# Expert stages in 32-row units: four units side by side in TensorE's column groups

## The chip, the cores and the metric

The kernel runs on one core of a Trainium2 chip. The metric is the device time of one launch in microseconds (us). A measured time is the median of a few runs; a profiled execution gives the trace.

TensorE (PE) multiplies, VectorE (DVE), ScalarE (ACT) and GpSimd (POOL) do the other arithmetic, and SyncE (SP) only issues reads. Each engine works through its own list of instructions in order and waits on semaphores for the others. DMA queues move data between DRAM and the on-chip memory SBUF; TensorE's results lie in eight PSUM banks.

## The reference

Two blocks of a transformer follow one another, each of two layers, on 512 tokens of width 1024 in fp32. The change lies in the second block alone, in the mixture of experts (the function hier_moe) of its two layers:

```
gates = softmax over 4 groups, best group taken; in it softmax over 4 experts,
        best two taken: each token goes to 2 of 16 experts, with weight wts
a   = einsum('td,edf->tef', t, w1)          # t: 512 x 1024; w1, w3: 16 x 1024 x 256
c   = einsum('td,edf->tef', t, w3)
act = silu(a) * c * gates
y   = einsum('tef,efd->td', act, w2)        # w2: 16 x 256 x 1024
h   = layer_norm(ALPHA*h + y + y_ple)       # y_ple: gated embedding, computed beside the router
```

The reference computes all 16 experts for all tokens. The kernel computes, for each token, the two experts with a gate that isn't zero: 1024 rows (a token with an expert) in all. One expert has 3 MB of weights: 2.1 MB of way in (w1 and w3) and 1.05 MB of way out (w2).

## The kernel before

**One list per engine.** `pe_program`, `act_program` and so on write out each engine's list. Stages follow one another: attention, feed-forward, retention, feed-forward, and then twice (mixers, router, experts). `UNITS` (line 65) lists the weight units, half a MB each, in the order in which TensorE takes them; SP walks the same list in `load_unit` (line 368), a bit out of order at the experts of layer 0 (`load_order`), and waits before a read until the place in SBUF that it goes to is given back.

**Precision in three products.** A weight unit W in fp32 is split into a high part (ScalarE, a rounding copy, `hi_upto`, line 401) and a low part (W minus high, `lo_upto`, line 416; in the experts VectorE does it, elsewhere GpSimd). Activations are split in the same way. `three` (line 523) then makes three products, high x high, low x high, high x low, where a full fp32 product would be one instruction. All matrix instructions are recorded at line 104, transposes at 107, ScalarE's at 110, VectorE's subtractions and additions at 116, its plain copies at 113.

**Router (`*_route`).** After the first norm of the layer, TensorE computes the logits, VectorE finds for each token its two experts and the row each of the 1024 pairs goes to. GpSimd writes the tokens to these rows of a DRAM buffer HD by indirect DMA; the signal `placed` tells when they have landed. Beside this the gated embedding is computed (`ep` events); its last product is the last one of TensorE before the experts.

**Experts.** HD is cut into blocks of 128 rows, all of one expert. Each of the 16 experts has one block, and 7 overflow blocks stand between them (`ORDER`), whose expert VectorE has computed and SP takes from memory (`value_load`, line 152); an overflow block that isn't needed has its reads skipped (`dma_if`, line 146), but its products are made all the same: 23 blocks. A block's way in has four units, u = 0 to 3, its way out two, u = 4 and 5. The order of TensorE is written out: way in of block 0, then for each n: way in of block n+1 (in the middle of it `pe_turn_hidden`, which transposes the hidden rows of block n), the turning of the rows of block n+2 (`pe_turn_block`, eight transposes), way out of block n. Each block thus has 12 x 3 = 36 matrix instructions, 8 + 2 transposes. ScalarE reads the rows of a block from HD, splits the turned rows, applies silu and stores the result to a DRAM buffer OD. At the end GpSimd gathers for each token its two rows of OD, and the second norm follows. Nine raw places in SBUF hold weight units that are read but not yet split; two of them are free at all times, the others from points in the router onwards, so reads of the first experts run beside the router.

Lines that the prediction refers to: 104 and 107 (TensorE), 110 (ScalarE), 113 and 116 (VectorE), 146 and 152 (SP: conditional reads, values taken into registers), 143 (reads issued by ScalarE), 149 (GpSimd's indirect DMA).

Of the kernel before, what the change touches and what calls it, by code (L numbers as in the profile page):

```python
# [23 lines left out]
NBLK = (2 * S + 16 * (P - 1)) // P  # L24
NOVER = NBLK - 16
EU = 6
ORDER = (0, 1, 2, 16, 3, 4, 17, 5, 6, 18, 7, 8, 19, 9, 10, 20, 11, 12, 21, 13, 14, 22, 15)
# [29 lines left out]
def _plan():  # L57
    plan = [("att", 20), ("ff0", 66), ("ret", 64), ("ff1", 66)]
    for i in range(2):
        plan += [(f"win{i}", 14), (f"wqa{i}", 4), (f"wqk{i}", 0, 1), ("dft", 0, 1), (f"wqk{i}", 1, 2), ("dft", 1, 4),  # L60
                 ("idft", 4), (f"wout{i}", 8), (f"ple{i}", 10), (f"moe{i}", EU * NBLK)]
    return [(name, i) for name, *n in plan for i in range(*n)]
# [5 lines left out]
def _expert_units():  # L68
    order = [(0, u) for u in range(4)]
    for b in range(NBLK):  # L70
        if b + 1 < NBLK:
            order += [(b + 1, u) for u in range(4)]
        order += [(b, 4), (b, 5)]
    return order


EXPERT_UNITS = _expert_units()
# [12 lines left out]
class Engine:  # L90
# [3 lines left out]
    def __init__(self, e):  # L94
        self.e, self.met = e, {}
# [120 lines left out]
def build(nc, io, out):  # L216
    ctx = ExitStack()
    with ctx:
# [14 lines left out]
        rt_at = nc.sbuf_base  # L233
        RT = sb("RT", [P, NR], F32R)
# [7 lines left out]
        WL = sb("WL", [P, 3, UB * P], F32R)  # L242
        PRM = sb("PRM", [P, NPRM])
# [8 lines left out]
        EXI = sb("EXI", [1, 2 * NOVER], mybir.dt.int32)  # L252
        WG = sb("WG", [P, 2, 160], F32R)
        HD = nc.dram_tensor("placed_in", (NBLK * P, D), F32, kind="Internal").ap()
        OD = nc.dram_tensor("placed_out", (NBLK * P, D), F32, kind="Internal").ap()
# [27 lines left out]
        ada_in = [signal(f"l_a{z}") for z in range(12)]  # L283

# [20 lines left out]
        class Weights:  # L305
            def __init__(self):
                n = len(UNITS)
                self.raw_aps = [RAW[:, i, :] for i in range(2)] + [BF[:, 6824 + 1024 * i:7848 + 1024 * i] for i in range(3)] + [
                    XF[:, 4096:5120], XF[:, 5120:6144], BF[:, 4776:5800], BF[:, 5800:6824]]
                self.raw_in = [signal(f"l_w{i}") for i in range(9)]  # L310
                self.parts = [(WH[:, i, :], WL[:, i, :]) for i in range(3)] + [
                    (RT[:, a:a + 1024], RT[:, a + 1024:a + 2048]) for a in (13312, 15360, 16384)]
                self.moe = [name.startswith("moe") for name, i in UNITS]
                self.plain = [name in ("dft", "idft") for name, i in UNITS]
                self.raw, self.part, self.raw_before, self.part_before, self.low = [], [], [], [], []
                turn, held = [0, 0, 0], {}
                for u, (name, i) in enumerate(UNITS):
                    far = self.moe[u] and i % 9 > 1
                    r = i % 9 if far else turn[0] % 2
                    turn[0] += not far  # L320
# [4 lines left out]
                    if not self.plain[u]:  # L325
                        if self.moe[u] and i % 5 in (0, 4):
                            p = 3 + i % 5 // 4
                        elif name.startswith("win") and i == 13:
# [3 lines left out]
                        else:  # L332
                            p = turn[2] % 3
                            turn[2] += 1
# [10 lines left out]
                    self.low.append("dve" if self.moe[u] else "pool")  # L345
                self.restart()

            def restart(self):
                self.u, self.b = -1, UB
                self.high = 0  # L350
                self.next_low = {"pool": 0, "dve": 0}

            def left_at(self, u):
# [3 lines left out]
                           pe_done.value(("unit", b)) if b is not None and self.plain[b] else 0)  # L357

            def last(self, i, *places):

                return [max(u for u, (name, j) in enumerate(UNITS) if name == f"moe{i}" and self.raw[u] == r) for r in places]

            def lo_done(self, u):
                return (dve_done if self.low[u] == "dve" else pool_done).at(("lo", u))
# [3 lines left out]
        def load_unit(sp, u):  # L368
# [4 lines left out]
            if not W.moe[u]:  # L373
                src = io[name][i]
            else:
                layer = int(name[3:])
                n, q = EXPERT_UNITS[i]
                blk = ORDER[n]
                if r >= 2:
                    sp.wait_ge(*pe_done.at(("s2", layer, 15, 1)))  # L380
                if r >= 5:
                    sp.wait_ge(*dve_done.at(("y", layer, 1)))
                if r >= 7:
                    sp.wait_ge(*placed.at(("sc", layer)))
                if blk < 16:
                    src = io[name][EU * blk + q]
                else:
                    sp.wait_ge(*dve_done.at(("route", layer)))
                    if q == 0:
                        z = blk - 16  # L390
                        W.bases[blk] = (sp.value_load(EXI[0:1, z:z + 1], 0, 15 * EU),
                                        sp.value_load(EXI[0:1, NOVER + z:NOVER + z + 1], 0, 1))
                    base, used = W.bases[blk]
                    src = io[name][bass.ds(base + q, 1), :, :].rearrange("a p f -> (a p) f")
                    sp.dma_if(used, W.raw_aps[r], src).then_inc(*W.raw_in[r].done(("raw", u), by=16))
                    return
            sp.dma_start(W.raw_aps[r], src).then_inc(*W.raw_in[r].done(("raw", u), by=16))

        W.bases = {}
# [3229 lines left out]
```

## Time and profile before

| | us |
|---|---|
| median of 3 runs (lowest, highest) | 3412.84 (3407.53, 3413.18) |
| profiled execution: span | 3411.3 |
| TensorE busy | 3192.4 (94%) |
| its weight loads | 2460.6 (72%) |
| VectorE busy | 1748.1 (51%) |
| ScalarE busy | 1320.9 (39%) |
| GpSimd busy | 1226.9 (36%) |
| data moved by DMA | 417.62 MB, mean 122 GB/s |

How to read it: the span is the time of the one execution that the trace shows; no time of the host lies in it, and the page gives no other time for this execution. Busy shares are means over the whole span. In 40 equal slices of the span, 85.3 us each, TensorE is at 8 or 9 tenths almost everywhere. The DMA engines are at 4 tenths or less from the third slice on, but for the experts: slices 30 to 32 (those of layer 0) have 8, 9 and 7, slices 37 to 39 (those of layer 1 and the time before them) 6, 9 and 9.

```profile
PE   6899988999999999999999998999899899888997
PEld 4566656888888768778678886846678777367786
DVE  5655546552321732323331115565689655667994
ACT  4243325121112422222332223343389633534894
PEclk9699989999999999999999999999999999999998
DMA  5300112444432112212133332214389722136994
```

### The profile page before, as it was taken

Reading aid. Unit: us, or ns where it says so; the run is one execution under the profiler, and the core shown is the slowest. Engines: PE = TensorE matmul, PEld = TensorE weight load, DVE = VectorE, ACT = ScalarE, POOL = GpSimd, SP = SyncE. Lnnn points to the kernel's source line nnn. Section 1 sums busy time; section 2 is a strip of 40 time slices with the busy share of each in tenths; the row PEclk is TensorE's granted clock in tenths of the full one; section 3 lists DMA queues with packets and bytes.
Section 4 is the critical chain, followed back from the end, with each engine's and each line's share of the span. In section 5 each row is a group of like instructions: output and inputs, shape, how many; then the busy total and the mean of one; then the engine's idle time right before and its main releaser. Section 6 shows DMA issues by size and latency. Waiting matters only on the chain.

```text
span 3411.3 us, 38695 instructions
## 1 busy us (share of the span) xinstructions
PE 3192.4 (94%) x15348; PEld 2460.6 (72%) x15348; DVE 1748.1 (51%) x2384; ACT 1320.9 (39%) x2050; POOL 1226.9 (36%) x734
## 2 busy tenths in 40 slices
PE   6899988999999999999999998999899899888997
PEld 4566656888888768778678886846678777367786
DVE  5655546552321732323331115565689655667994
ACT  4243325121112422222332223343389633534894
POOL 2343333444443433325255554544300136342001
PEclk9699989999999999999999999999999999999998
DMA  5300112444432112212133332214389722136994
GB/s 202 105 19 25 62 68 82 159 142 144 149 116 81 56 54 65 62 44 82 48 116 99 95 97 68 75 37 132 117 292 336 270 69 69 50 101 214 409 337 150
DMA packets 119603, 417.62 MB, mean 122 GB/s; under 512 B 12928, under 2 KB 17536, under 8 KB 118528
## 3 DMA queue, kind: packets, MB, share of 16 engines
q1 hardware_dynamic: 92640, 324.05, 28.0%
q10 hardware_dynamic: 22176, 74.32, 5.9%
q0 software_dynamic: 4608, 16.78, 1.3%
q8 instruction: 122, 2.00, 0.2%
q14 instruction: 57, 0.47, 0.0%
HBM read 403.04 MB, written 46.66 MB: 132 GB/s over the span
## 4 chain that ended last, share of the span: by engine, by line
PE 76%; DVE 13%; ACT 4%; DMA 2%; issue 2%; POOL 2%; SPq 0%; ACTq 0%; DVEq 0%; POOLq 0%
PE PS L104 75%; DVE SCR L128 2%; DVE SCR L116 2%; DVE SCR L122 2%; PE PS L107 2%; ACT RT L110 1%; ACT SCR L110 1%; DVE XF L122 1%; ACT WH L110 1%; DVE XF L116 1%; DMA BF<-in_moe 1%; DVE SCR L119 1%; DVE SM L116 1%; DMA BF<-in_ada 1%; DVE BF L128 1%
## 5 line engine op out<-in xcount | busy, mean ns | idle before, releaser
L104 PE MATMUL PS<-RT,WH 128*128 128x512 f32 (+1 forms) x5728 | 1541.8, 371 | 65.0 <-DVE RT L122 26.2
L104 PEld LDWEIGHTS PS<-RT,WH 128*128 128x128 f32 x5728 | 1042.0, 192 | 309.4 <-issue 55.0
L116 POOL TENSOR_TENSOR WL<-RAW,WH 128x1024 fp32r<-128x1024 f32 x286 | 704.0, 2464 | 863.2 <-ACT WH L110 863.0
L104 PE MATMUL PS<-RT,WL 128*128 128x512 f32 (+1 forms) x2864 | 936.7, 368 | 0.0
L110 ACT ACTIVATE WH<-RAW 128x1024 fp32r<-128x1024 f32 x324 | 340.5, 1055 | 647.5 <-PE PS L104 558.5
L104 PEld LDWEIGHTS PS<-RT,WL 128*128 128x128 f32 x2864 | 499.6, 193 | 58.1
L116 POOL TENSOR_TENSOR RT<-SCR,RT 128x512 fp32r<-128x512 f32 (+2 forms) x174 | 231.2, 1335 | 467.0 <-ACT RT L110 331.3
L104 PE MATMUL PS<-WH,RT 128*128 128x256 f32 (+1 forms) x1528 | 389.2, 335 | 4.8 <-DVE RT L116 3.7
L116 DVE TENSOR_TENSOR SCR<-PS,SCR 128x256 f32<-128x256 f32 (+1 forms) x128 | 68.1, 545 | 495.3 <-PE PS L104 468.5
L104 PEld LDWEIGHTS PS<-WH,RT 128*128 128x128 f32 x1528 | 263.0, 191 | 33.2 <-DVE RT L116 5.7
L122 DVE SCALAR_TENSOR_TENSOR XF<-PS,SM,XF 128x512 f32<-128x512 f32 x240 | 150.0, 658 | 225.5 <-PE PS L104 225.3
L104 PE MATMUL PS<-BF 128*128 128x512 f32 (+2 forms) x612 | 261.3, 607 | 1.9 <-DVE SCR L116 1.9
L104 PE MATMUL PS<-WL,RT 128*128 128x256 f32 (+1 forms) x764 | 252.6, 331 | 0.0
L110 ACT ACTIVATE BF<-PS 128x512 f32<-128x512 f32 (+3 forms) x352 | 159.1, 493 | 219.4 <-PE PS L104 212.0
L110 ACT ACTIVATE SCR<-PS 128x512 f32<-128x512 f32 (+2 forms) x220 | 112.7, 515 | 334.5 <-PE PS L104 292.1
L104 PE MATMUL PS<-RT 128*128 128x512 f32 (+1 forms) x1044 | 220.0, 357 | 12.9 <-DVE RT L116 12.9
L110 ACT ACTIVATE RT<-SCR 128x512 fp32r<-128x512 f32 (+2 forms) x130 | 72.1, 572 | 348.0 <-DVE SCR L116 336.9
L104 PEld LDWEIGHTS PS<-RT 128*128 128x128 f32 x1044 | 171.0, 191 | 40.3 <-issue 11.8
L149 POOL DMA_INDIRECT BF<-placed_out,PLACE x12 | 11.3, 945 | 493.4 <-DMA placed_out<-BF 490.4
L104 PEld LDWEIGHTS PS<-BF 128*128 128x128 f32 (+2 forms) x612 | 99.6, 187 | 109.3 <-issue 84.2
L128 DVE RECIPROCAL SCR<-SCR 128x512 f32<-128x512 f32 (+2 forms) x46 | 117.2, 2548 | 83.3 <-ACT SCR L110 83.3
L104 PEld LDWEIGHTS PS<-WL,RT 128*128 128x128 f32 x764 | 146.0, 191 | 11.8
(196 smaller groups left out, 3518.5 us busy)
## 6 DMA issues: line engine op xcount, KB each, us to landing
BF<-in_moe SPq DMA_DIRECT2D x152, 512.0 KB, 5.7
RAW<-in_ff SPq DMA_DIRECT2D x132, 512.0 KB
BF<-in_ada SPq DMA_DIRECT2D x64, 512.0 KB, 4.5
RAW<-in_ret SPq DMA_DIRECT2D x64, 512.0 KB
RAW<-in_moe SPq DMA_DIRECT2D x64, 512.0 KB
XF<-in_moe SPq DMA_DIRECT2D x60, 512.0 KB, 7.1
BF<-placed_in ACTq DMA_DIRECT2D x46, 512.0 KB, 6.7
placed_out<-BF ACTq DMA_DIRECT2D x46, 512.0 KB, 7.3
```

The source lines that it names most:

```text
L104: return NOTHING if self.e is None else self.e.matmul(o, w, x, start=first, stop=last)
L107: return NOTHING if self.e is None else self.e.transpose(o, x, ident)
L110: return NOTHING if self.e is None else self.e.activation(*a, **k)
L116: return NOTHING if self.e is None else self.e.tensor_tensor(*a)
L119: return NOTHING if self.e is None else self.e.tensor_scalar(*a)
L122: return NOTHING if self.e is None else self.e.scalar_tensor_tensor(*a)
L128: return NOTHING if self.e is None else self.e.reciprocal(o, x)
L149: return NOTHING if self.e is None else self.e.indirect_dma_start(*a)
```

## The change

The 1024 rows are cut into units of 32 rows of one expert instead of blocks of 128: at most 47 units (`NUNIT`), listed by expert, those that aren't needed at the end. Four units that follow one another in the list make a block of 128 rows, so there are 12 blocks (`NQ`); the units of a block may have four different experts. The order of TensorE's stages by block (`STEPS`) is as before, with 12 blocks in place of 23.

A matrix instruction of the experts now has 32 columns of activations: column group g (of 4) of TensorE holds the turned rows of unit g of the block, and streams the weights of that unit's expert, 512 elements of each partition. The four groups of a step have different weights and write different rows of the same PSUM bank. The products are plain fp32: no high and low parts, one instruction each. A step is 2 x 4 instructions, a block has 6 steps, 48 instructions.

Weights: five places of 3 MB (`PLACES`) in one view `ALL` of SBUF hold one whole expert each. Which place and expert a unit has is computed by VectorE in the router (some 24 more small instructions), written to DRAM by SP as a table and read back into one partition; SP, TensorE, ScalarE and VectorE load the values into registers. TensorE reads the weights of group 0 straight from the place by a register address; those of groups 1 and 2 are copied by VectorE, and those of group 3 by ScalarE, to fixed places (`COPIES`) with room for two steps. The copies of step t wait for the products of step t - 2.

Reads: `sp_experts` goes through the units. For each it loads three values and issues a read of 2.1 MB (way in), and later one of 1.05 MB (way out), both skipped where the unit has the same expert as the unit before it in the list. From unit 5 on, a read of unit j waits, whether it is skipped or not, until TensorE has come to the last step (`u` = 3 for the way in, 5 for the way out) of block (j - 5) // 4. The reads of a block in order: way in of block n+1, units 0 to 3, then way out of block n, units 0 to 3. Units 2, 3 and 4 wait besides for the last product of the embedding, an event of the norm and `placed`. SP takes up the list when it has issued the reads of the embedding, and nothing of the experts is read before. In the router some buffers have moved (`LTB`, `XB`, `GOT`, `OB`).

In layer 0 the constants of the next layer (c_21) are read at the end of the expert stage instead of at the end of the router, and the first two weight units of the next layer (`win1`) wait for the last product of the experts.

The core of the diff:

```diff
-NBLK = (2 * S + 16 * (P - 1)) // P
-NOVER = NBLK - 16
-ORDER = (0, 1, 2, 16, 3, 4, 17, 5, 6, 18, 7, 8, 19, 9, 10, 20, 11, 12, 21, 13, 14, 22, 15)
+ROWS = 32
+NUNIT = (2 * S + 16 * (ROWS - 1)) // ROWS
+NQ = -(-NUNIT // 4)
+EW = 6144
+PLACES = (14336, 31400, 39680, 6144, 24576)
...
+    def registers(self, name, x, n, high):
+        if self.e is None:
+            return [0] * n
+        regs = [self.e.alloc_register(f"{name}{z}") for z in range(n)]
+        self.e.reg_load(regs if n > 1 else regs[0], x)
+        return [self.e.snap(r, min_val=0, max_val=h) for r, h in zip(regs, high)]
...
+            if (name, i) in (("win1", 0), ("win1", 1)):
+                sp.wait_ge(*pe_done.at(("eo", 0, NQ - 1, 1)))
...
             for tl in range(4):
                 t = pe.transpose(o[:, 20 * tl:20 * tl + 20], LGS[0:20, tl * P:tl * P + P], IDT[0:20, 0:20])
+                if tl < 2:
+                    t.then_inc(*(in_free, out_free)[tl].done(("first", i)))
...
+        XB = [XF[:, 4096:5120], XF[:, 5120:6144]]
+        OB = [RTX[:, 6144 + 1024 * z:7168 + 1024 * z] for z in range(2)]
+        COPIES = [[RTX[:, 14336 + 1024 * z:15360 + 1024 * z] for z in range(3)], [RTX[:, 17408:18432], RAW[:, 0, :], RAW[:, 1, :]]]
+
+        def sp_experts(sp, i):
+            sp.wait_ge(*dve_done.at(("route", i)))
+            sp.dma_start(ED, EXT[0:4 * NQ, :]).then_inc(*table_in.done(by=16))
+            sp.dma_start(EA, EXT[0:4 * NQ, 1:2]).then_inc(*table_in.done(("made", i), by=16))
+            sp.wait_ge(*table_in.at(("made", i)))
+            sp.dma_start(EXR, ED.rearrange("j c -> (j c)").unsqueeze(0)).then_inc(*table_in.done(by=16))
+            sp.dma_start(EXA, EA.rearrange("j c -> (j c)").unsqueeze(0)).then_inc(*table_in.done(("table", i), by=16))
+            sp.wait_ge(*table_in.at(("table", i)))
+            sp.wait_ge(*pe_done.at(("wo", i, 7, 0)))
+            unit = {}
+
+            def load(n, z):
+                a, size, sem = ((0, 4096, in_free), (4096, 2048, out_free))[z]
+                for j in range(4 * n, min(4 * n + 4, NUNIT)):
+                    if j == 2 and not z:
+                        sp.wait_ge(*pe_done.at(("ep", i, 7, 0)))
+                    if j == 3 and not z:
+                        sp.wait_ge(*dve_done.at(("x", ("ln2", i), 7)))
+                    if j == 4 and not z:
+                        sp.wait_ge(*placed.at(("sc", i)))
+                    c = 4 * (j % 4 * NQ + n)
+                    if not z:
+                        unit[j] = sp.registers(f"unit{i}_{j}_", EXR[:, c:c + 3], 3, (15, max(PLACES), 1))
+                    row, to, new = unit[j]
+                    if j >= len(PLACES):
+                        sp.wait_ge(*sem.at(("used", i, (j - len(PLACES)) // 4)))
+                    sp.dma_if(new, ALL[:, bass.ds(to + a, size)], io[f"moe{i}"][bass.ds(row, 1), :, a:a + size].rearrange(
+                        "a p f -> (a p) f")).then_inc(*unit_in[n][z].done((i, n, z), by=16))
+
+            load(0, 0)
+            for n in range(NQ):
+                if n + 1 < NQ:
+                    load(n + 1, 0)
+                load(n, 1)
+
+        def step_before(n, u):
+            t = STEPS.index((n, u))
+            return STEPS[t - 2] if t >= 2 else None
+
+        def copies(n, u):
+            return COPIES[STEPS.index((n, u)) % 2]
+
+        def wait_copy(eng, i, n, u):
+            if u in (0, 4):
+                eng.wait_ge(*unit_in[n][u // 4].at((i, n, u // 4)))
+            before = step_before(n, u)
+            eng.wait_ge(*pe_done.at(("step", i) + before if before else ("ep", i, 7, 0)))
+
+        def act_copy(act, i, n, u):
+            wait_copy(act, i, n, u)
+            act.activation(copies(n, u)[2], ALL[:, bass.ds(act.at[n] + 1024 * u, 1024)], ACT.Copy).then_inc(
+                *act_done.done(("cp", i, n, u)))
+
+        def dve_copy(dve, i, n, u):
+            wait_copy(dve, i, n, u)
+            for g in range(2):
+                dve.tensor_copy(copies(n, u)[g], ALL[:, bass.ds(dve.at[NQ * g + n] + 1024 * u, 1024)]).then_inc(
+                    *dve_done.done(("cp", i, n, u)))
+
+        def pe_step(pe, i, n, u, outs, x, first, last, events):
+            if u in (0, 4):
+                pe.wait_ge(*unit_in[n][u // 4].at((i, n, u // 4)))
+            pe.wait_ge(*dve_done.at(("cp", i, n, u)))
+            pe.wait_ge(*act_done.at(("cp", i, n, u)))
+            for z in range(2):
+                for g in range(4):
+                    w = copies(n, u)[g - 1][:, 512 * z:512 * z + 512] if g else ALL[:, bass.ds(pe.at[n] + 1024 * u + 512 * z, 512)]
+                    t = pe.matmul(outs[z][32 * g:32 * g + 32, :], x[z][:, 32 * g:32 * g + 32], w, first[z], last[z])
+                    if z and not g and u in (3, 5):
+                        t.then_inc(*(in_free if u == 3 else out_free).done(("used", i, n)))
+                t.then_inc(*pe_done.done(*events[z], *([("step", i, n, u)] if z else [])))
...
         def pe_way_in(pe, i, n):
...
-                for z in range(2):
-                    k = 2 * u + z
-                    events = ([("unit", W.u)] if z else []) + ([("wi", i, n)] if k == 7 else [])
-                    three(pe, o, XTP[n % 2].pair(k), [x[:, 512 * z:512 * z + 512] for x in w], k == 0, k == 7, events)
+                k = 2 * u
+                pe_step(pe, i, n, u, [o, o], [XT[n % 2][:, k, :], XT[n % 2][:, k + 1, :]], (k == 0, False), (False, k == 6),
+                        ([], [("wi", i, n)] if u == 3 else []))
...
         def pe_experts(pe, i):
+            pe.wait_ge(*table_in.at(("table", i)))
+            pe.at = pe.registers(f"at{i}_", EXA[:, 0:NQ], NQ, [max(PLACES)] * NQ)
...
         def act_experts(act, i):
+            act.wait_ge(*table_in.at(("table", i)))
+            act.at = act.registers(f"at{i}_", EXA[:, 3 * NQ:4 * NQ], NQ, [max(PLACES)] * NQ)
+            for n, u in STEPS:
+                act_copy(act, i, n, u)
+                if (n, u) == (1, 1):
+                    act_way_in(act, i, 0)
+                elif u == 1 and n >= 2:
+                    act_way_out(act, i, n - 2)
+                elif u == 3 and n:
+                    act_hidden_turned(act, i, n - 1)
+                elif u == 5 and n + 1 < NQ:
+                    act_way_in(act, i, n + 1)
+                    if n + 2 < NQ:
+                        act_turn_block(act, i, n + 2)
+            act_hidden_turned(act, i, NQ - 1)
+            act_way_out(act, i, NQ - 2)
+            act_way_out(act, i, NQ - 1)
+            if i == 0:
+                act_constants(act, "c_21", "c_a", 0, ("c_2", 1))
+                hi_upto(act, ("eo", i, NQ - 1, 1), unit_of("win1", 1))
...
         def dve_experts(dve, i):
+            dve.wait_ge(*table_in.at(("table", i)))
+            dve.at = dve.registers(f"at{i}_", EXA[:, NQ:3 * NQ], 2 * NQ, [max(PLACES)] * 2 * NQ)
+            for n, u in STEPS:
+                dve_copy(dve, i, n, u)
+                if (n, u) == (1, 1):
+                    dve_way_in(dve, i, 0)
+                elif (n, u) == (NQ - 1, 4):
+                    dve_way_in(dve, i, n)
+                elif u == 0 and n >= 2:
+                    dve_way_in(dve, i, n - 1)
```

## Rows read from the trace of the kernel before

**Rows 1.** Page: shares of the chain that ended last; a DMA queue's packets, MB, share.

```profile
PE 76%; DVE 13%; ACT 4%; DMA 2%; issue 2%; POOL 2%; SPq 0%; ACTq 0%; DVEq 0%; POOLq 0%
...
q1 hardware_dynamic: 92640, 324.05, 28.0%
```

**Rows 2.** The chain in order of time, expert stages: start us, us, what.

```profile
2471.96 5.00 PE PS L104 x22
...
2498.89 0.87 PE PS L107 x8
2499.76 5.47 PE PS L104 x24
2505.23 0.22 PE PS L107 x2
2505.45 2.77 PE PS L104 x12
...
2700.84 3.03 PE PS L104 x12
...
3119.88 5.68 PE PS L104 x25
...
3182.45 11.72 DMA XF<-in_moe
...
3352.42 3.05 PE PS L104 x12
```

**Rows 3.** Busy time by stretch: us, PE, PEld, DVE, ACT, POOL, clock, DMA share, GB/s.

```profile
2500.00:2600.00 100.00, 99.57 (x488) 82.38 (x488) 93.93 (x108) 92.17 (x129) 0.00 (x0) 1.00 0.94 328
3180.00:3240.00 60.00, 58.21 (x276) 46.09 (x276) 52.99 (x61) 51.05 (x73) 0.00 (x0) 1.00 1.02 410
```

**Rows 4.** Timeline of TensorE in the attention: start us, us, operation, tiles, count.

```profile
114.47 0.33 PE L104 MATMUL PS<-BFR,IDR 128*128 128x128 f32 x1
114.73 1.07 PE L104 MATMUL PS<-RTX,SM 128*32 128x256 f32 x16
115.73 0.38 PE L104 MATMUL PS<-BFR,RT 64*128 64x256 f32 x1
```

**Rows 5.** Busy time by stretch, columns as in rows 3: end of layer 0.

```profile
2708.00:2717.00 9.00, 2.40 (x11) 2.43 (x12) 0.00 (x0) 0.00 (x0) 6.87 (x8) 0.50 0.75 249
2718.00:2728.00 10.00, 10.00 (x92) 10.00 (x91) 4.66 (x6) 2.41 (x3) 5.56 (x3) 1.00 0.72 266
```

**Rows 6.** Groups by line and shape: count, busy us, mean ns, idle before.

```profile
L113 DVE COPY XF<-SCR 128x512 f32<-128x512 f32 x4 | 1.7, 428 | 0.1
...
L116 DVE TENSOR_TENSOR WL<-BF,WH 128x1024 fp32r<-128x1024 f32 x23 | 27.7, 1220 | 3.2 <-ACT WH L110 3.2
L110 ACT ACTIVATE WH<-BF 128x1024 fp32r<-128x1024 f32 x23 | 24.0, 1056 | 1.6 <-issue 1.2 <-ACT RT L110 0.2
L110 ACT ACTIVATE BF<-PS 128x512 f32<-128x512 f32 x22 | 11.7, 585 | 0.0
```

**Rows 7.** SP's lines 152 and 146: ns min/median/max, first and last start.

```profile
L152 SPq TENSOR_LOAD <-EXI x28: 262/278/652, 2493.3 to 3316.4; - x28
L152 SPq FUSED_REGOPS  x28: 152/158/187, 2493.8 to 3316.7; - x28
...
L146 SPq FUSED_REGOPS  x84: 151/151/157, 2494.7 to 3333.1; - x84
L146 SPq DMA_DIRECT2D BF<-in_moe x42: 83/89/347, 2494.9 to 3330.7; - x42
```

**Rows 8.** DMA issues, the constants c_f: count, KB each, median us to landing.

```profile
BF<-in_c_f ACTq DMA_DIRECT2D x2, 1600.0 KB, 8.5
```

**Rows 9.** The tile of these constants: landing times of the two reads.

```profile
DMA to landing us min/median/max: 6.6/8.5/10.4
```

**Rows 10.** Timeline of VectorE after the router: idle time before in brackets.

```profile
2456.89 0.69 DVE L116 TENSOR_TENSOR SCR<-PS,SCR 128x512 f32<-128x512 f32 x1 [7.30 <-PE PS L104]
```

**Rows 11.** Timeline of TensorE at the end of layer 0's expert stage.

```profile
2714.60 8.90 PE L104 MATMUL PS<-SCR,BF 128*128 128x128 f32 x64 [10.76 <-DMA BF<-placed_out,PLACE]
```

More of the change, by code:

```diff
@@ L356, in left_at @@
                 return max(0 if p is None else pe_done.value(("unit", p)),
-                           pe_done.value(("unit", b)) if b is not None and self.plain[b] else 0)
-            def last(self, i, *places):
-                return [max(u for u, (name, j) in enumerate(UNITS) if name == f"moe{i}" and self.raw[u] == r) for r in places]
+                           pe_done.value(("unit", b)) if b is not None and self.plain[b] else 0,
+                           pe_done.value(("eo", 0, NQ - 1, 1)) if UNITS[u][0] == "win1" else 0)
             def lo_done(self, u):
-                return (dve_done if self.low[u] == "dve" else pool_done).at(("lo", u))
+                return pool_done.at(("lo", u))
         W = Weights()
@@ L414, in hi_upto, with lo_upto @@
                 act.activation(hi, W.raw_aps[W.raw[u]], ACT.Copy).then_inc(*act_done.done(("hi", u)))
-        def lo_upto(eng, name, event, last=len(UNITS)):
-            done = dve_done if name == "dve" else pool_done
-            while W.next_low[name] < len(UNITS):
-                u = W.next_low[name]
-                if W.plain[u] or W.low[u] != name:
-                    W.next_low[name] += 1
+        def lo_upto(pool, event, last=len(UNITS)):
+            while W.next_low < len(UNITS):
+                u = W.next_low
+                if W.plain[u]:
+                    W.next_low += 1
                     continue
@@ L874, in pool_ada @@
         def pool_ada(pool):
-            lo_upto(pool, "pool", "start", 0)
+            lo_upto(pool, "start", 0)
             for k in range(8):
@@ new lines, in sp_experts @@
+        def sp_experts(sp, i):
[26 more added lines that the diff above has]
+            load(0, 0)
+            for n in range(NQ):
+                if n + 1 < NQ:
+                    load(n + 1, 0)
+                load(n, 1)
@@ L3382, in pool_program @@
             pool_result(pool)
-        def load_order(first):
-            order = []
-            for u in range(first, len(UNITS)):
-                name, i = UNITS[u]
-                early = [u + 10 + z for z in range(2, 7)] if name.startswith("ple") and i == 0 else []
-                order += early + ([u] if u not in order else [])
-            return order
         def sp_program(sp):
@@ L3396, in sp_program @@
             first = UNITS.index(("ff0", 0))
-            for u in load_order(0):
+            for u, (name, i) in enumerate(UNITS):
                 load_unit(sp, u)
+                if name.startswith("ple") and i == 9:
+                    sp_experts(sp, int(name[3:]))
                 if u in ada_after:
@@ L3490, in shape_constants @@
     lower = np.where(p[:, None] < p[None], 1.0 / P, 0.0)
-    c["c_m"] = np.concatenate([lower, *[v[None] + np.zeros((P, 1)) for v in (np.arange(16), 15 - np.arange(16),
-                                                                          np.repeat(np.arange(NOVER), 16))]], 1).astype(f)
+    place = np.array([PLACES[e % len(PLACES)] for e in range(16)])
+    c["c_m"] = np.concatenate([lower, (p % NQ + p // NQ / 4)[:, None], np.arange(16)[None] + np.zeros((P, 1)),
+                               np.diff(place, prepend=0)[None] + np.zeros((P, 1))], 1).astype(f)
     return {k: np.ascontiguousarray(x) for k, x in c.items()}
```

342 lines of the change are left out of this document (140 added, 202 removed).

## The prediction

> **What bounds the kernel now.** I read the page first: the chain that ended last is 76% TensorE [rows 1]. The change touches only the two expert stages, so I then took the chain inside them. In layer 0 the last product before the experts ends at 2476.96 and the last expert product at 2703.87: 226.9 us. In layer 1 the same stretch runs from 3125.56 to 3355.47: 229.9 us [rows 2]. The chain shows a beat: 2.77 + 0.87 + 5.47 + 0.22 = 9.33 us per 128-row block, all of it TensorE [rows 2], and 23 blocks x 9.33 = 215. The table of stretches agrees: TensorE 99.6%, VectorE 94%, ScalarE 92% busy in 2500 to 2600 [rows 3]. Layer 1 adds three gaps, the first of 11.7 us and the others like it, in which the chain waits for expert reads, at 410 GB/s [rows 2, 3]: there the reads bind. So this stage is bound by three-product matmuls, with VectorE, ScalarE and the reads close behind.
>
> **What the change removes.** Per 128 rows, 36 products leave, 0.228 us each: 5.47 us holds 24 of them [rows 2]. In their place a step has two groups of four plain fp32 products, each 32 columns wide, 512 columns long. The trace has such groups at 256 columns: 16 products in four groups take 1.07 us at full clock; the last product takes about 0.40 from its start to its end (the single product behind it: 0.38), so (1.07 - 0.40) / 3 = 0.22 a group [rows 4]. At 512 columns that doubles: 0.43 us, and 0.86 at half clock. A block has 12 groups: 5.2 us, plus ten turns at 0.11. That is half of today's block, and 12 blocks replace 23. TensorE would need 75 us per layer; it is no longer the bound.
>
> **What it adds: copies.** Three of the four weights of a step are copied first: two 128x1024 copies on VectorE, one on ScalarE, 72 steps per layer. ScalarE keeps the instructions it has per block now (six of 1.06 us, four of 0.6 and two short ones [rows 6]), so about 9 us per block. For VectorE the nearest row is a copy between SBUF tiles, 428 ns at 512 columns; the 1024-column row is a two-input subtract, 1.22 us [rows 6]. Ends for the copy: 0.43 and 1.22. I take 0.65, because the copy row is the same instruction. A pair with handing over and register work is then 1.4 us (register work bounds: nothing, if it runs under the copy before, to 0.25 per address, from the 151 ns of SP and a gap on either side [rows 7]).
>
> **What it adds: waits.** I worked the router of the reference on its inputs: layer 0 has 40 used units in 16 experts (units 0, 2, 5, 7, 10, 12, 15, 16, 17, 19, 22, 25, 28, 30, 34, 38 begin an expert), layer 1 has 41 (0, 1, 2, 3, 4, 11, 16, 24, 26, 28, 29, 32, 35, 37, 38, 40). The trace fits: q1 moved 324.05 MB [rows 1], and without the 404 other half-MB reads and the result this leaves 210 expert reads, 192 + 18, three overflow blocks.
> Unit j waits for the block of unit j - 5. For block n+1, columns 1 to 3 thus wait until block n has finished its way in, and TensorE does block n+1's way in right after it, with only the way out of block n-1 (two steps, eight turns, about 3 us) between. SP is in order: behind the waiting read stand the register loads and reads of the next columns, then the reads of way-out weights. VectorE, ScalarE and TensorE all wait for the four landings of a block.
> - SP per unit: one load 0.28 and three checks at 0.16 plus gaps, 1.0 us (bounds 0.3, where the checks ran under something else, and 1.4, three loads with checks); a skipped read 0.24 bare, 0.65 with two addresses and gaps; an issued one 0.9 (0.55 before it starts) [rows 7].
> - Landing: a read of 1600 KB, 1.64 MB, landed in 6.6 us [rows 8, 9]; 0.46 MB more at 410 GB/s is 1.1, so 7.75 us for a way-in half of 2.10 MB; 5.1 for a second behind it. Ends: 5.1 (no fixed part) and 10.4 (the slower of the two such reads [rows 9]). The block's own 0.5 MB row read shares the engines: I add 0.6.
> - From release to all landed: no new expert 4.0 (0.65 x 3 + 1.0 x 2); new in column 1: 9.0; column 2: 10.6; column 3: 12.3; two of them: 14.1. New in column 0 is issued a block earlier and is hidden.
> - From landing to the next release: four pairs 5.6, the gate product 0.42, the last step's products and their drain 1.3: 7.3. Where TensorE has stood idle the clock falls: it was 0.50 in 2708 to 2717, after the idle stretch behind the first expert stage, and at full again from 2718 [rows 5]. After a stall I add 1.0, two steps at 0.86 more each, partly under the copies: 8.3.
> Block time: 11.3 without a late read, else 17.3, 18.9, 20.6, 22.4.
>
> **Sum.** Layer 0, blocks 1 to 11: 22.4 + 18.9 + 20.6 + 22.4 + 18.9 + 17.3 + 3 x 18.9 + 2 x 11.3 = 199.8. Before: unit 2 is new but its read waits for the last product of the stage ahead (its place is under those weights): 1.6 + 7.75, 24 register values on VectorE up to 10.5, then 7.5: 18.0. After: two ways out at the copies' pace (5.6), the last hidden turn with its trips (2), low clock (2.9): 10.5. Total 228.3 against 226.9: +1.4.
> Layer 1: 11.3 + 20.6 + 3 x 11.3 + 18.9 + 17.3 + 20.6 + 22.4 + 2 x 11.3 = 167.6; start with two late reads 14.5 + 8.3 = 22.8; block 0's way-out weights (4.2 MB, issued only after its release and needed 11.3 later): +6; end 10.5. Total 206.9 against 229.9: -23.0.
> Reads and rows are 63 MB per layer, 153 us at 410 GB/s, below both totals, so the queue isn't the bound; the wait is.
> Elsewhere: some 24 small VectorE instructions for the table, 0.2 us each, lie in a gap of 7.30 us [rows 10]; were it gone they would cost 5. The table's two trips through DRAM, at the fixed part of a read, 6.6 - 4.0 = 2.6, and SP's issue, then end some 12 us before the last product ahead. At the end of layer 0 the reads of the next layer's first two units and its 1.4 MB of constants are now issued beside the gather: bounds 0 and 5.8 (2.4 MB at 410 GB/s) on the 10.8 us wait [rows 11]; I take 3.
> Sum: +1.4 - 23.0 + 3 = -18.6; 3411.3 - 18.6 = 3392.7, said as **3393**. The runs' median, 3412.84, lies 1.5 above the profiled span, too little to matter.
>
> **A rule that speaks against it.** The trace shows a full-array product at 114.47 (0.33 long), the first 32-column group at 114.73, before its end, and the next full-array one at 115.73, before the group's end at 115.80 [rows 4]: no pause is seen. The Trainium skill (TensorEngine Tiling (Array Packing), Tiling Modes, Key Properties) says that changing the tiling mode drains TensorE. Under that rule a block has four changes (row turns and hidden turn, in and out); as a mechanism of this kernel, priced from the rows at 0.40 - 0.22 = 0.18 us each, 24 blocks pay 17 us: about 3410, no change. That is a rival, with a small chance since the row contradicts it.
>
> **Rivals.**
> - *Cheaper release, high clock.* Register loads cost 0.55 and skips 0.4, and the clock stays up: 1.7 less for a quiet block, 1.8 for a late one, 39 in all: 3354. For it: SP's bare durations [rows 7]; against: idle stretches of 5 to 10 us do lower the clock [rows 5].
> - *VectorE becomes the bound* (slower). A copy takes as long as the stage's 1024-wide subtract, 1.22 us [rows 6]. A pair is 2.5, a way in 4.4 longer, 24 x 4.4 = 106, less 14 of clock loss then hidden: about 3485. It decides from 0.75 us a copy (18.6 / 96 = 0.19 more per pair, 0.1 per copy). Against: the 428 ns row.
> - *Half clock all through the stage* (slower). A step is 2.1 instead of 1.4 in quiet blocks and ways out too: some 45 more, 3438. For it: the clock stood at 0.50 (1.2 GHz) where TensorE worked 2.40 of 9.00 us; against: it was back at 1.00 (2.4 GHz) in the next stretch, of dense work [rows 5].
> - *Skipped reads move data after all.* 47 units x 3.15 MB = 148 MB, 361 us a layer: about 3680. Against: 210 reads in q1, where 2 x 23 x 6 = 276 were issued, so the 66 skipped ones moved nothing [rows 1].
>
> **How the numbers follow.** Chances: forecast 0.42, cheaper release 0.27, VectorE 0.13, half clock 0.08, drains 0.06, the rest, slower, 0.04. The forecast's own range is 3375 to 3412. A measurement here can tell about 0.2%, 7 us. Faster: 0.32 of the forecast, 0.27, and 0.01 of the drains, 0.60. Same: 0.07 and 0.05, 0.12. Slower: 0.03 + 0.13 + 0.08 + 0.04 = 0.28. The range 3340 to 3475 leaves out most of the VectorE rival, the rest, and the tail of the cheap one: under 2 in 10.
>
> **What would show it.** Right: way-in steps start after an idle stretch in 14 of 22 blocks, the releaser being a read of expert weights; quiet blocks near 11.3 us; layer 0 about as long as now, layer 1 shorter by some 23; 128x1024 VectorE copies near 0.65 us; groups of four at 0.43. Wrong: a steady block time in both layers without such idle time (then copies or TensorE bind), copies at 1.22, or blocks of layer 0 much under 17 us, which would mean that the reads are issued earlier than I have them.

## The result, and the profile after

The changed kernel takes 3442.77 us (median of 4 executions, 3428.95 to 3448.67) against 3411.86 before (median of 4): a ratio of 1.0088, 95% interval 1.0066 to 1.0109. It is slower by 31 us. The forecast was 3393, faster by 19. Run a second time (e9_unchanged), it gave 3442.38, ratio 1.0090 (1.0070 to 1.0109). One run of e3_half_products below, 3803.25 us at a clock of 0.757, fell in the chip's slow state and stands in none of the numbers.

The page after: the span, busy time of TensorE, the chain's shares, the queue of the reads, the counted HBM traffic, and the two groups of instructions that the change added.

```profile
span 3427.2 us, 40080 instructions
...
PE 3064.2 (89%) x15776; PEld 2189.5 (64%) x15776; DVE 1533.9 (45%) x2270; ACT 1133.0 (33%) x1786; POOL 1229.9 (36%) x734
...
q1 hardware_dynamic: 71880, 314.61, 26.2%
...
HBM read 542.39 MB, written 29.36 MB: 167 GB/s over the span
...
PE 73%; DVE 12%; DMA 6%; ACT 4%; issue 2%; SPq 2%; POOL 1%; DVEq 0%; ACTq 0%; POOLq 0%
...
L105 PE MATMUL PS<-ALL,SCR 128*32 x576 | 295.7, 662 | 149.3 <-DVE SCR L117 97.3
...
L114 DVE COPY RTX<-ALL 128x1024 f32 x216 | 142.5, 691 | 272.4 <-DMA ALL<-in_moe 180.8
```

DMA had 2% of the chain [rows 1], now it has 6%, and SP's own list, which had nothing, 2%: work that was hidden has come onto the path that sets the end.

The profiled execution is the shortest of the four. It lies 16 us above the profile of before, not 31, because it is 16.2 us ahead before the experts begin, where almost nothing was changed: 9 to 10 of them between 152 and 180 us, in the attention. Stretches over nearly the same work, columns as in rows 3 (the third figure from the right is the clock): the kernel before, the changed kernel, and the changed kernel in its second profiled execution (e9).

```profile
152.00:180.00 28.00, 26.98 (x113) 16.78 (x110) 8.33 (x24) 2.75 (x8) 0.00 (x0) 0.56 0.38 132
```

```profile
152.00:171.00 19.00, 17.14 (x122) 10.51 (x115) 8.81 (x26) 2.10 (x7) 0.00 (x0) 1.00 0.54 194
```

```profile
152.00:180.00 28.00, 26.98 (x110) 16.90 (x111) 8.82 (x24) 3.24 (x8) 0.00 (x0) 0.56 0.36 132
```

The same changed kernel has a clock of 1.00 there in one execution and 0.56 in the other, as the kernel before has, so the lead is no effect of the change. Most of the spread of the executions lies ahead of the change, too: of the 17 us between these two spans, 13.8 are there at the first expert product (2472.47 and 2486.29). The stages of the experts by themselves, from the last product ahead to the last expert product, as in the prediction:

| us | before | forecast | after | after - before |
|---|---|---|---|---|
| layer 0: start / blocks 1 to 11 / end | | 18.0 / 199.8 / 10.5 | 20.4 / 219.8 / 12.5 | |
| layer 0, sum | 226.9 | 228.3 | 252.7 | +25.8 |
| layer 1: start / blocks 1 to 11 / end | | 22.8 / 167.6 / 16.5 | 28.4 / 191.1 / 12.9 | |
| layer 1, sum | 229.9 | 206.9 | 232.4 | +2.5 |
| end of layer 0, the store of the last block | | +3 | | +3.9 |

25.8 + 2.5 + 3.9 = 32.2 us, which is the 31 of the medians. Both layers missed the forecast by about the same amount, 24.4 and 25.5 us, most of it in blocks 1 to 11 (20.0 and 23.5).

Two blocks of layer 0 show it. First a late block in the chain of waits of the changed kernel (start us, us, what): block 2, whose column 2 needs a new expert.

```profile
2501.47 3.57 PE PS L105 x29
...
2505.05 0.18 SPq L147
...
2505.45 0.67 SPq L156
...
2506.52 0.35 SPq L147
...
2506.92 0.67 SPq L156
...
2507.98 6.46 DMA ALL<-in_moe
...
2515.17 0.69 DVE RTX L114
2515.86 0.34 DVE SCR L117
...
2516.20 5.46 PE PS L105 x32
2521.66 0.37 PE PS L108 x2
2522.03 3.56 PE PS L105 x29
...
2525.61 0.18 SPq L147
```

Read from the top: TensorE releases (2505.05), SP looks at column 1, loads three values for column 2 (0.67), issues its read (2506.52), loads column 3's, the data land at 2514.44, VectorE copies, TensorE makes four steps, and at 2525.61 the next release comes. In these 20.56 us each piece waits for the one before it; only SP's last load lies beside the landing. Then a quiet block, without a late read:

```profile
2681.00 3.64 PE PS L105 x32
2684.64 0.37 PE PS L108 x2
2685.01 3.57 PE PS L105 x32
2688.58 1.02 PE PS L108 x8
2689.60 1.90 PE PS L105 x16
```

Here the reads cost nothing, and TensorE is busy all through; the way in takes 7.58 and the block 12.34. The row of 32 products is two steps, 1.74 each from start to start; I had 0.86 each. Stretches of the changed kernel, columns as in rows 3: the start of the late way in, and two quiet blocks.

```profile
2514.00:2520.00 6.00, 3.80 (x20) 1.02 (x24) 2.83 (x5) 2.98 (x5) 0.00 (x0) 0.51 1.03 425
...
2681.00:2705.00 24.00, 23.39 (x204) 6.97 (x204) 14.52 (x23) 15.57 (x21) 0.00 (x0) 1.00 0.26 89
```

The late way in starts at 0.51 (1.2 GHz) behind 6.57 us in which TensorE waited, and the quiet blocks run at 1.00.

### The profile page after: what moved, and what is told of

It reads as the page before. It is cut to its first block, busy times and chain, and to the rows that moved or that the text cites. A ratio compares the mean times of both kernels' runs of the same rounds, so it can differ in the third digit from the quotient of the medians.

```text
span 3427.2 us, 40080 instructions
## 1 busy us (share of the span) xinstructions
PE 3064.2 (89%) x15776; PEld 2189.5 (64%) x15776; DVE 1533.9 (45%) x2270; ACT 1133.0 (33%) x1786; POOL 1229.9 (36%) x734
## 3 DMA queue, kind: packets, MB, share of 16 engines
q1 hardware_dynamic: 71880, 314.61, 26.2%
HBM read 542.39 MB, written 29.36 MB: 167 GB/s over the span
## 4 chain that ended last, share of the span: by engine, by line
PE 73%; DVE 12%; DMA 6%; ACT 4%; issue 2%; SPq 2%; POOL 1%; DVEq 0%; ACTq 0%; POOLq 0%
PE PS L105 73%; DMA ALL<-in_moe 4%; DVE SCR L129 2%; DVE SCR L117 2%; DVE SCR L123 2%; ACT SCR L111 1%; ACT RT L111 1%; PE PS L108 1%; DVE XF L123 1%; SPq L156 1%; DVE BF L129 1%; ACT WH L111 1%; DVE SM L132 1%; DVE RTX L114 1%; POOL RT L117 1%
## 5 line engine op out<-in xcount | busy, mean ns | idle before, releaser
L111 ACT ACTIVATE WH<-RAW 128x1024 fp32r<-128x1024 f32 x286 | 301.0, 1055 | 625.7 <-PE PS L105 574.0
L105 PE MATMUL PS<-ALL,SCR 128*32 x576 | 295.7, 662 | 149.3 <-DVE SCR L117 97.3
L105 PE MATMUL PS<-RTX,SCR 128*32 128x512 f32 x1152 | 295.8, 689 | 0.0
L105 PEld LDWEIGHTS PS<-ALL,SCR 128*32 128x32 f32 x576 | 62.9, 120 | 338.6 <-issue 337.9
L117 DVE TENSOR_TENSOR SCR<-PS,SCR 128x512 f32<-128x512 f32 (+1 forms) x106 | 58.9, 572 | 486.2 <-PE PS L105 472.0
L114 DVE COPY RTX<-ALL 128x1024 f32 x216 | 142.5, 691 | 272.4 <-DMA ALL<-in_moe 180.8
L111 ACT ACTIVATE SCR<-PS 128x512 f32<-128x512 f32 (+1 forms) x270 | 136.8, 526 | 329.4 <-PE PS L105 223.0
L111 ACT ACTIVATE BF<-PS 128x512 f32<-128x512 f32 (+3 forms) x260 | 109.5, 459 | 210.9 <-PE PS L105 204.0
L105 PE MATMUL PS<-WH,RT 128*128 128x256 f32 x864 | 161.6, 283 | 1.1 <-DVE BF L120 1.1
L111 ACT ACTIVATE RTX<-ALL 128x1024 f32 x72 | 76.3, 1060 | 228.6 <-DMA ALL<-in_moe 165.2
```

What stands on the lines that cost most here:

```text
L105: return NOTHING if self.e is None else self.e.matmul(o, w, x, start=first, stop=last)
L111: return NOTHING if self.e is None else self.e.activation(*a, **k)
L114: return NOTHING if self.e is None else self.e.tensor_copy(*a)
L117: return NOTHING if self.e is None else self.e.tensor_tensor(*a)
```

## The experiments

**What a wait costs: e2_known_waits.**

```diff
-                    if j >= len(PLACES):
-                        sp.wait_ge(*sem.at(("used", i, (j - len(PLACES)) // 4)))
+                    if held_until(i, j) is not None:     # j begins an expert e >= 5: (FIRST[i][e - 4] - 1) // 4
+                        sp.wait_ge(*sem.at(("used", i, held_until(i, j))))
```

> Reads of experts that a place still holds from before wait for nothing, and a new expert's read waits only for the last block that uses the expert five before it, with these constants written in from the routing of these inputs (so it holds for these inputs alone). Theory A: the late reads vanish, every block takes the 12.4 us of the quiet ones: layer 0 20.4 + 11 x 12.4 + 12.5 = 169 instead of 253, layer 1 28.4 + 136 + 12.9 = 178 instead of 232, in all about 3443 - 138 = 3305. Rival B (the reads bind: 63 MB a layer at 300 GB/s, 210 us): 3443 - 43 - 22 = 3378. If the wait isn't what costs: 3443.

Measured: 3302.74 (3288.96 to 3314.23), ratio 0.9696 (0.9674 to 0.9718); theory A had 3305. 19 of the 22 blocks behind the first of each layer take at most 13.2 us, the others 13.6, 14.8 and 23.2 (block 4 of layer 0, which waits for reads). A stretch of the stage in layer 0:

```profile
2545.00:2630.00 85.00, 82.42 (x722) 26.66 (x716) 55.45 (x90) 59.57 (x81) 0.00 (x0) 1.00 0.68 282
```

TensorE works 97% of that stretch at full clock. So the wait is worth 135 to 140 us (by the ratios and by the medians): with it the same blocks, products and copies make the kernel slower than before, and without it 3% faster.

**What TensorE's price costs: e3_half_products.**

```diff
-            for z in range(2):
...
+            z = u - 4 if u >= 4 else 0
...
```

> Each step makes one of its two sets of four products (ways in: the first; ways out: the first in step 4, the second in step 5), so half of the expert products are left out; copies, reads and waits stay. This gives TensorE the price per step that I had forecast (0.86 instead of 1.74). Theory C (the step that failed is TensorE's price): the way in of a late block falls from 9.3 to about 6 (copies' pace of 1.4 a step), a quiet block from 12.4 to about 10; over both layers 45 to 80 us, 3365 to 3398. If the landings or SP's walk were mis-sized instead: under 20 us, 3425 or more.

Measured: 3373.81 (3364.68 to 3379.77), ratio 0.9889 (0.9861 to 0.9917), 69 us less than the changed kernel and inside the range of theory C. With TensorE's step at the price of the forecast, the kernel is faster than before, on the side that the forecast had, and 19 us below the forecast: the other steps together were put too high by that much.

**What bounds a block when no read is late: e12_known_half,** the two edits together.

> The waits of e2_known_waits and the halved products of e3_half_products (half of the expert products are left out). It asks what bounds a block once no read is late. Theory (TensorE's price, 6 steps x 1.74 + 1.4 + gaps = 12.34): with steps at the copies' pace of 1.4 a block falls to about 10, 22 blocks x 2.2 less some reads that are then waited for: 3302 - 35 to 45, about 3262. Rival (the reads bind, 63 MB a layer at some 350 GB/s is 180 us): 3295 to 3302.

Measured: 3270.82 (3263.82 to 3274.73), ratio 0.9592 (0.9570 to 0.9614): 32 us below e2 (35 by the ratios), nearly what the theory had. Behind the wait TensorE's price is the next bound. With it halved too, undisturbed blocks take 9.2 to 9.4 us, but eight of the 22 take 12.0 to 20.3, with VectorE waiting for expert reads ahead of each: there the reads come next.

**A wait that holds for any routing: e5_table_waits.** VectorE's table has the count of blocks that free the place, in a column that the change computes and doesn't use.

```diff
+                        unit[j] = (*sp.registers(..., 3, (15, max(PLACES), 1)), sp.value_load(EXR[:, c + 3:c + 4], 1, 32))
...
-                        sp.wait_ge(*sem.at(("used", i, (j - len(PLACES)) // 4)))
+                        sp.e.wait_ge(sem.sem, until)
```

> The waits of the reads come from the fourth column of the table that VectorE computes and that the changed kernel leaves unused: the count of blocks that must be done before the place of this unit's expert is free. So it holds for any routing. SP loads it as one more value per unit, and all values of a block before its first wait. Theory A: as with the constants from the routing, the late reads vanish; SP spends 47 x 0.3 us more for the loads, beside the other work: 3303 to 3312. Rival: SP's walk (four units at 1.3 us with two loads, then four way-out units) becomes the beat of a block, over 12.3 us a block: 3320 or more.

Measured: 3316.35 (3311.43 to 3319.63), ratio 0.9738 (0.9719 to 0.9757). Most blocks are at 12.34 again, but five are between 13.7 and 21.1, and it is 14 us behind e2, between the ranges of theory A and of the rival. SP's walk isn't the beat, since most blocks keep 12.34. SP waits for each unit in order, also for those whose read is skipped, and has a load more for each; which of the two makes the 14 us wasn't taken apart. It beats both kernels.

**SP's walk: e1_values_first.**

```diff
+                if not z:
+                    for j in range(4 * n, min(4 * n + 4, NUNIT)):
+                        c = 4 * (j % 4 * NQ + n)
+                        unit[j] = sp.registers(f"unit{i}_{j}_", EXR[:, c:c + 3], 3, (15, max(PLACES), 1))
...
```

> SP loads the three values of all four units of a block before it waits for the first of them; the waits, reads and all other engines are as in the changed kernel. Theory A (a late block is one serial chain: TensorE's release, SP's walk to the read, the landing, the first copies, way-in products that start at half clock): one unit costs SP 0.67 for the load and 0.25 for the rest, so a new expert in column 2 is read 0.9 us earlier and one in column 3 1.8 earlier, one in column 1 no earlier; over both layers some 15 us, 3443 to about 3428. Rival B (the queue and the landings set the beat, not the issue): no change, 3443.

Measured: 3440.10 (3430.52 to 3441.71), ratio 1.0078 (1.0061 to 1.0096). That is 3 us less than the changed kernel, within the spread; theory A's 15 didn't come, and rival B holds. The same block 2 in its chain:

```profile
2516.09 0.18 SPq L147
...
2516.77 0.35 SPq L147
...
2517.43 7.57 DMA ALL<-in_moe
...
2526.77 5.77 PE PS L105 x32
```

SP gets from the release to the end of its walk in 1.34 us instead of 2.93, and to the read in 0.68 instead of 1.47. The landing comes 0.5 earlier behind the release (8.91 instead of 9.39), and the products take 5.77 instead of 5.46 where they start at half clock. The beat stays: 20.40 instead of 20.56.

**The clock: e4_busy_tensore, and the same kernel again as e11_busy_again,** beside the unchanged one (e9_unchanged).

```diff
+            if n in ((1, 2, 3, 4, 5, 6, 7, 8, 9), (2, 6, 7, 8, 9))[i]:
+                for q in range(28):
+                    pe.matmul(o[:, 0:P], MEAN[1024][:, :], MEAN[1024][:, :], True, True)
```

> In the 14 blocks whose reads are late, TensorE makes 28 products of 128 x 128 constants (some 6 us at full clock) into the bank that the way in then overwrites, while it waits for the reads. Theory A: TensorE is at full clock when the reads land, the first two steps of a late block take 1.74 each instead of 3.4 and 2.3, 1.8 to 2.2 us less per block, 14 blocks: 3443 to about 3415. Rival (the copies' pace or a drain sets these steps, not the clock): no gain, or some us slower.

> The changed kernel as it is, beside the next two on the same chip, since e1, e4 and e8 differ from it by less than the spread of its executions (3429 to 3449). All theories: 3435 to 3445, late blocks of layer 0 with a beat of 20.4 to 20.7.

> The kernel of e4 a second time. If the half clock after each stall is worth what e4 measured: 12 to 18 us less than e9_unchanged, and ways in of 7.6 instead of 9 to 10 in most late blocks. If e4's gain was the spread of executions: within 5 us of e9_unchanged.

Measured: e4 3427.94, ratio 1.0049 (1.0034 to 1.0065), 15 us less than the changed kernel. The second time it was 3445.76, ratio 1.0097 (1.0075 to 1.0119), beside 3442.38 of the unchanged kernel on the same chip. So the 15 us didn't repeat, as the second theory of e11 has it. The traces show where the gain goes. A late block of e4:

```profile
2518.81 7.77 DMA ALL<-in_moe
...
2528.21 3.64 PE PS L105 x32
```

```profile
2520.40 6.52 PE L105 MATMUL PS<-MEAN 128*128 128x128 f32 x56
```

The products start at full clock: 3.64 for the first two steps where the changed kernel had 5.46. But the landing is later. Means over the 14 late blocks (from SP's issues, VectorE's first copy of a block and TensorE's products in each trace):

| us | release to last new read issued | to first copy | to first product | way in | block |
|---|---|---|---|---|---|
| changed kernel; again (e9) | 2.16; 2.15 | 8.57; 8.71 | 1.63; 1.63 | 9.34; 9.36 | 21.70; 21.86 |
| e1 | 1.18 | 9.31 | 1.63 | 9.67 | 21.79 |
| e4; again (e11) | 2.15; 2.15 | 9.50; 9.53 | 1.77; 1.74 | 8.17; 8.40 | 21.58; 21.82 |
| e8; again (e13) | 1.18; 1.18 | 10.02; 9.98 | 2.12; 2.10 | 7.97; 7.96 | 21.29; 21.21 |

In e4 the way in gets 1.1 us shorter on the mean, and the landing 0.9 longer, in both executions. What makes the landing longer isn't shown; that it repeats to 0.1 us speaks against chance. The constants also cost something themselves: in block 2 of layer 1 TensorE first waits for the way-out weights of block 0, and comes to the constants when the reads of block 2 have nearly landed or are there. The first product then starts 5.09 and 3.82 us behind the first copy in e4 and e11, and 8.68 and 8.66 in e8 and e13, instead of 1.64.

**Both: e8_first_and_busy, and again as e13_first_busy_again.**

> The edits of e1_values_first and e4_busy_tensore together. By themselves they gave 3 and 15 us. Theory: in e1 the reads are issued 1.1 us earlier per late block, and TensorE's products then start earlier but stay longer at half clock, which takes most of it back (way in 9.1 instead of 8.9, the beat of layer 0 stays at 20.4 to 20.7). With TensorE kept at full clock this loss is gone, and the two together give more than their sum: 25 to 35 us less than the changed kernel, 3408 to 3418. Rival (the landings, not the clock, took the gain of e1): the sum, 18 us, or less: 3425 or more.

> The kernel of e8 a second time. In its trace the blocks of layer 0 with a new expert in column 2 took 18.6 to 19.3 where those of e4 took 18.8 to 20.1. Theory (the earlier issue is worth 0.6 us in each of some 12 late blocks once the clock stays up): 5 to 10 us less than e11_busy_again. Rival (the landing takes it back): within 4 us of e11_busy_again.

Measured: 3428.42, ratio 1.0074 (1.0051 to 1.0096), and 3432.36, ratio 1.0074 (1.0057 to 1.0092), 10 us below the unchanged kernel beside it and 13 below e11. The 25 to 35 us of e8's theory did not come; the second time's 5 to 10 us did, or a little more. e8 lies in the range of its rival. From the first to the last expert product, where the spread of the attention has no part, the two layers together take 453.3 and 457.9 us in the changed kernel (its two executions), 455.4 in e1, 455.9 and 458.4 in e4 and e11, and 446.1 and 445.0 in e8 and e13. So neither edit gains by itself and both together gain some 10 us, or by estimate 16 without the late constants in block 2 of layer 1 (3187.46, where its first product starts in e8, less 3181.01, where the constants do); the longer landing takes the rest.

**The end of layer 0: e10_known_c21_late.**

```diff
-                act_constants(act, "c_21", "c_a", 0, ("c_2", 1))    # before act_table
...
+                act_constants(act, "c_21", "c_a", 0, ("c_2", 1))    # behind square(2)
```

> e2_known_waits with the constants of the next layer (c_21, 1.4 MB) read some 45 us later, behind the third square of the norm. Theory: the store of the last block of layer 0 landed in 6.5 us instead of 2.6 since these constants and two weight units are read beside it; without the constants it lands in 3 to 4 us, and the gather starts 2 to 3.5 us earlier: 3302 to about 3299. Rival: the two weight units alone (1 MB) hold the store up, no change.

Measured: 3299.56 (3294.35 to 3302.39), 3 us below e2 and within its spread. The theory fell: the store of the last block still takes 6.4 us. In the kernel before, in the changed one and in e10, each from its chain:

```profile
2704.51 2.61 DMA placed_out<-BF
```

```profile
2714.11 6.46 DMA placed_out<-RTX
```

```profile
2650.45 6.41 DMA placed_out<-RTX
```

In e10 the constants are issued at 2688.6, long behind it, but the first of the next layer's weight units at 2649.9, just ahead of it. The store ahead of it in e10, of the same size and with no read issued beside it, landed in 2.6 us. So the rival, these two reads alone, is what is left; a kernel without them wasn't tried.

## Why the prediction was wrong

**The step that failed** is the one that the prediction put as "(1.07 - 0.40) / 3 = 0.22 a group", "At 512 columns that doubles: 0.43 us" and "a step has two groups of four plain fp32 products". In the row of 16 products [rows 4] I took each of the 16 for one instruction, so four groups. A plain fp32 product stands in the trace as two records. The group of rows on `ALL` above shows it: column group 0 has 2 x 72 instructions per layer, 288 in all, and the page counts 576. In e4, 28 products in the code stand as x56. So those 16 records were two groups of four, not four; the code makes them there as two tiles of four products (lines 1218 and 738 of the kernel before). The timeline of TensorE in a step at half clock, where a step has four sets of four records, and the start of two steps that follow one another at full clock:

```profile
2516.20 1.06 PE L105 MATMUL PS<-ALL,SCR 128*32 x1 [6.57 <-DVE SCR L117]
2516.21 1.07 PE L105 MATMUL PS<-RTX,SCR 128*32 128x512 f32 x3
2517.05 1.06 PE L105 MATMUL PS<-ALL,SCR 128*32 x1
...
2517.91 1.06 PE L105 MATMUL PS<-ALL,SCR 128*32 x1
...
2518.76 1.06 PE L105 MATMUL PS<-ALL,SCR 128*32 x1
...
2519.61 0.75 PE L105 MATMUL PS<-ALL,SCR 128*32 x1
...
2521.96 0.62 PE L105 MATMUL PS<-ALL,SCR 128*32 x1
...
2522.41 0.59 PE L105 MATMUL PS<-ALL,SCR 128*32 x1
...
2523.70 0.59 PE L105 MATMUL PS<-ALL,SCR 128*32 x1
```

One set is 0.85 here and 0.43 at full clock, as I had it, but a step is four of them: 3.41 and 1.74. A block costs TensorE 6 x 1.74 + 1.4 = 11.8 us, where before it was 9.33 [rows 2]: half as many blocks, but not half the work. The forecast had 75 us of TensorE per layer; it is 12 x 11.8 = 142.

This one term makes the sign. Landing to release was put at 8.3 in a late block and measured 1.63 + 9.34 = 10.97; in 14 late blocks that is 37 us. A quiet block was put at 11.3, at the pace of the copies, and is 12.34, at that of TensorE. e3 gives the term directly: 69 us. The measured time lies inside the range of 3340 to 3475, but through a term that no rival had; that the rival of half clock had 3438 is luck, since its mechanism isn't there.

The other steps:

- **The wait was right, and its size nearly.** "TensorE does block n+1's way in right after it": 14 of 22 blocks are late by it, as forecast. Release to landing was put at 9.0 to 14.1 by column, 11.5 on the mean over these blocks, and is 2.16 + 8.57 = 10.73. What the wait is worth as a whole I did not weigh: 135 to 140 us (e2).
- **SP's price per unit was too low for the load** (0.28 for one value [rows 7]; three at once take 0.67, below), but one check stands in the trace for a load, not three, and the walk past a read and two skips took 2.93 us (chain of block 2) where I had 0.65 + 0.9 + 0.65 + 2 x 1.0 = 4.2: two errors that go against each other. SP's row of line 156:

```profile
L156 SPq TENSOR_LOAD <-SM x94: 662/669/2230, 2450.0 to 3343.2; - x94
```

- **The copies were right.** 691 ns for 1024 columns, put at 0.65, between the ends 0.43 and 1.22. VectorE as the bound is refuted: in quiet blocks TensorE waits for nothing.
- **The clock after a stall** was put at +1.0 and is +1.76 (9.34 less 7.58), larger since a step holds twice the records (3.41 less 1.74 a step). Half clock all through is refuted (1.00 in quiet blocks).
- **New experts in column 0** were put as hidden. In block 4 of layer 1 one was late: SP, in order, issued its read at 3208.55, 7.4 us behind the release that it waits for, and it landed at 3219.69; the block took 15.5 instead of 12.34.
- **Late way-out weights** were priced for block 0 of layer 1 alone, at +6. There TensorE waited 3.80 us for them, beside the late read of block 2, so they added nothing to it (20.1, put at 20.6). But block 11 of layer 1, put as quiet, took 16.1: TensorE waited for the way-out weights of block 9's two new experts, issued only behind the release at 3334.70, and then started at half clock.

```profile
3335.79 0.35 SPq L147
...
3336.52 7.24 DMA ALL<-in_moe
...
3345.55 8.90 PE PS L105 x64
```

- **The start of layer 1**: two late reads, as priced, but landed 18.3 us after the last product ahead instead of 14.5; with TensorE's steps 28.4 instead of 22.8.
- **Skipped reads move nothing**, as argued: 324.05 less 210 reads of 0.524 MB, and 32 experts of 3.146 MB more, is 314.6, and q1 moved 314.61.
- **The pause at a change of tiling.** The Trainium skill (TensorEngine Tiling (Array Packing), Tiling Modes, Key Properties) says that changing the tiling mode drains TensorE. Here that costs little at most: the quiet way in is four steps of 1.74 and 0.37 of turns, 7.33 of 7.58 us, which leaves 0.25 for two changes and every gap, where the rival had 0.36 for the changes alone.

## What to carry to other kernels

Before a price is taken from a row of matrix products, count the instructions of that line in the code against the records in the trace: in these traces a plain fp32 product has two, a product of rounded halves one (36 a block in the code and in [rows 2]). A wait that must hold for the worst routing costs in every routing; where the exact count is already known on the chip, wait for that (135 to 140 us by constants, 120 to 126 by the table). A serial chain of issue, landing and low clock doesn't give back what is cut from one link: 1.0 us off SP's walk and 1.4 off the way in moved a late block by 0.5 together (1.1 without block 2 of layer 1).

## What the runs showed of the hardware

- The page's HBM line counts skipped reads as if they had moved: read 403.04 MB before and 542.39 after, while q1 moved 9.4 MB less. With 62 skipped units of 3.146 MB now and 66 of 0.524 MB before (+160.4), q1's 9.4 less, and 22 row blocks of 0.524 MB less (11.5), +139.5 comes out, and +139.35 is measured.
- Issuing a read takes SP 0.34 to 0.41 us, and a skipped one 0.08 to 0.12; 124 of the 188 are skipped:

```profile
L147 SPq DMA_DIRECT2D ALL<-in_moe x188: 82/93/414, 2451.3 to 3363.1; - x188
```

- With TensorE kept busy through the wait, reads of the same size landed 0.9 us later, in two executions of each kernel. The cause is open.
